# The sample's output projection with rounded y and its rest side by side, and the sample last but one

### What is the reference?

```python
ya = rms_norm(h, g_a) * silu(za)
yb = rms_norm(ob, g_b) * silu(zb)
y = concatenate([ya, yb], axis=-1) @ w_out      # 2048 x 1024
x_out = x + gate[:, None] * y
out = rms_norm(x_out, g_final)                  # y_prompt (1024 rows), y_sample (64 rows)
```

### What does the change do?

OUT_TILES puts the sample at position 7 and tile 7 at position 8. For the sample the rest of y is written into columns 64 to 127 of y_hi, beside the rounded part. Where k and a group of columns took three matmuls, the sample now takes two: one with 128 stationary columns (rounded y and rest together) against the rounded weights, whose results stand in PSUM partitions 0 to 63 and 64 to 127, and one with 64 columns against the rest of the weights. VectorE scales all 128 partitions, for which the norms of the sample are copied to partitions 64 to 127, and then copies partitions 64 to 127 to partitions 0 to 63 and adds them. The wait for the output buffer stands earlier in the sequence of each tile.

```diff
@@ -147,10 +147,18 @@
 
+OUT_TILES = (0, 1, 2, 3, 4, 5, 6, 8, 7)
 OUT_ORDER = [(0, 0), (1, 0), (2, 0), (3, 0), (0, 1), (1, 1)]
 for _t in range(4, NT):
     OUT_ORDER += [(_t, 0), (_t - 2, 1)]
 OUT_ORDER += [(NT - 2, 1), (NT - 1, 1)]
+
+
+def is_sample(t):
+
+    return OUT_TILES[t] == NT - 1
+
+
 WO_PASS = 4
 AHEAD = 2
 PT_TILES = AHEAD + 1
...
@@ -1016,9 +1025,10 @@
                     split_q(0)
             def split_y(e):
-                rows_ = tile_at(OUT_ORDER[e][0])[1]
+                rows_ = tile_at(OUT_TILES[OUT_ORDER[e][0]])[1]
                 pool.wait_ge(y_hi_done, e + 1)
-                pool.tensor_tensor(y_lo[:, e % 2, :, 0:rows_], y_raw[:, e % 2, :, 0:rows_],
+                rest = y_hi[:, e % 2, :, rows_:2 * rows_] if is_sample(OUT_ORDER[e][0]) else y_lo[:, e % 2, :, 0:rows_]
+                pool.tensor_tensor(rest, y_raw[:, e % 2, :, 0:rows_],
                                    f32(y_hi[:, e % 2, :, 0:rows_]), ALU.subtract).then_inc(y_lo_done, 1)
 
...
@@ -1697,11 +1707,21 @@
             def out_step_of(e, k):
                 t, half = OUT_ORDER[e]
-                rows_ = tile_at(t)[1]
+                rows_ = tile_at(OUT_TILES[t])[1]
                 wh, wl = (woa_hi, woa_lo) if half == 0 else (wob_hi, wob_lo)
                 b = 2 if e < INSIDE else 2 * ((e - INSIDE) % 4)
                 for q in range(2):
                     cols = slice(512 * q, 512 * (q + 1))
+                    if is_sample(t):
+
+                        for part in ((0, 1) if k == 0 else (1, 0)):
+                            if part == 0:
+                                x = nc.tensor.matmul(ps[:, b + q, :], y_hi[:, e % 2, k, :], wh[:, k, cols],
+                                                     start=(k == 0), stop=(k == KT - 1))
+                            else:
+                                x = nc.tensor.matmul(ps[0:rows_, b + q, :], y_hi[:, e % 2, k, 0:rows_], wl[:, k, cols],
+                                                     start=False, stop=False)
+                        continue
                     x = split3(k, y_hi[:, e % 2, k, 0:rows_], y_lo[:, e % 2, k, 0:rows_], wh[:, k, cols], wl[:, k, cols],
                                ps[0:rows_, b + q, :], k == 0, k == KT - 1)
                 return x
...
@@ -2213,6 +2233,7 @@
             dve.wait_ge(ssa_read, 2)
             inv_rms(2, ssq[:, 1, :], rstd[:, 1, :])
+            V.tensor_copy(rstd[T_SAMPLE:P, 1, NT - 1:NT], rstd[0:T_SAMPLE, 1, NT - 1:NT]).then_inc(pair_rows, 1)
 
             n0 = bias_at(2)
...
@@ -2240,11 +2261,12 @@
             def scale_first(t):
                 e = OUT_ORDER.index((t, 0))
-                r = slice(0, tile_at(t)[1])
+                r = slice(0, P)
+                i = OUT_TILES[t]
                 dve.wait_ge(proj_ready, e + 1)
                 if t >= 3:
                     dve.wait_ge(fin_sq, t - 2)
-                V.tensor_scalar(acc[t % 3][r, :], banks(e, r), rstd[r, 1, t:t + 1], None, ALU.mult).then_inc(a_scaled, 1)
+                V.tensor_scalar(acc[t % 3][r, :], banks(e, r), rstd[r, 1, i:i + 1], None, ALU.mult).then_inc(a_scaled, 1)
             def banks(e, r):
                 b = 2 if e < INSIDE else 2 * ((e - INSIDE) % 4)
...
@@ -2313,24 +2335,34 @@
             V.tensor_copy(ssq[0:T_SAMPLE, 2, 8:9], ps[0:T_SAMPLE, 6, 16:17]).then_inc(ssb_read, 1)
             dve.wait_ge(ssb_read, 2)
             inv_rms(3, ssq[:, 2, :], rstd[:, 2, :])
+            V.tensor_copy(rstd[T_SAMPLE:P, 2, NT - 1:NT], rstd[0:T_SAMPLE, 2, NT - 1:NT]).then_inc(pair_rows, 1)
+            dve.wait_ge(pair_rows, 2)
             for k in range(4, KT):
                 split_wob(k)
             dve.wait_ge(gf_in, 16)
             dve.wait_ge(grow_read, 2)
             for t in range(NT):
-                rows_ = tile_at(t)[1]
+                i = OUT_TILES[t]
+                rows_ = tile_at(i)[1]
                 r = slice(0, rows_)
                 e = OUT_ORDER.index((t, 1))
                 y, w = y_fin[r, t % 2, :], acc[t % 3][r, :]
+                both = acc[t % 3][:, :]
                 dve.wait_ge(proj_ready, e + 1)
                 dve.wait_ge(a_scaled, t + 1)
-                V.scalar_tensor_tensor(w, banks(e, r), rstd[r, 2, t:t + 1], w, ALU.mult, ALU.add).then_inc(out_step, 1)
+                V.scalar_tensor_tensor(both, banks(e, slice(0, P)), rstd[:, 2, i:i + 1], both, ALU.mult, ALU.add).then_inc(out_step, 1)
                 dve.wait_ge(out_step, 3 * t + 1)
-                V.tensor_tensor(w, w, gate_rows[r, 0 if t < NT - 1 else 1, :], ALU.mult).then_inc(out_step, 1)
+                if t >= 2:
+                    dve.wait_ge(y_out[t % 2], 16 * (t // 2))
+                if is_sample(t):
+
+                    V.tensor_copy(y, both[T_SAMPLE:P, :]).then_inc(pair_rows, 1)
+                    dve.wait_ge(pair_rows, 3)
+                    V.tensor_tensor(w, w, y, ALU.add).then_inc(pair_rows, 1)
+                    dve.wait_ge(pair_rows, 4)
+                V.tensor_tensor(w, w, gate_rows[r, 0 if i < NT - 1 else 1, :], ALU.mult).then_inc(out_step, 1)
                 dve.wait_ge(out_step, 3 * t + 2)
                 dve.wait_ge(xres_in[t % 2], 16 * (t // 2 + 1))
-                if t >= 2:
-                    dve.wait_ge(y_out[t % 2], 16 * (t // 2))
                 V.tensor_tensor(y, w, x_res[r, t % 2, :], ALU.add).then_inc(out_step, 1)
                 dve.wait_ge(fin_sq, t + 1)
                 inv_rms(4 + t, ssq[:, 0, :], rstd[:, 0, :], rows_, slice(t, t + 1))
```

More of the change, by code:

```diff
@@ L582, in build @@
     out_step = sem("out_step")
+    pair_rows = sem("pair_rows")
     fin_sq = sem("fin_sq")
@@ L813, in load_y @@
                 t, half = OUT_ORDER[e]
-                t0, rows_ = tile_at(t)
+                t0, rows_ = tile_at(OUT_TILES[t])
                 if e >= 2:
@@ L848, in load_x @@
             def load_x(t):
-                rows_ = tile_at(t)[1]
+                rows_ = tile_at(OUT_TILES[t])[1]
                 if t >= 2:
                     sp.wait_ge(out_step, 3 * (t - 1))
-                sp.dma_start(x_res[0:rows_, t % 2, :], row_slice(x_rows, t)).then_inc(xres_in[t % 2], 16)
+                sp.dma_start(x_res[0:rows_, t % 2, :], row_slice(x_rows, OUT_TILES[t])).then_inc(xres_in[t % 2], 16)
             def store_y(t):
-                rows_ = tile_at(t)[1]
+                rows_ = tile_at(OUT_TILES[t])[1]
                 sp.wait_ge(fin_done, t + 1)
-                sp.dma_start(row_slice(y_rows, t), y_fin[0:rows_, t % 2, :]).then_inc(y_out[t % 2], 16)
+                sp.dma_start(row_slice(y_rows, OUT_TILES[t]), y_fin[0:rows_, t % 2, :]).then_inc(y_out[t % 2], 16)
             def load_wob(k):
```

### What did one profiled run look like?

One profiled execution on the slowest core, in us unless ns is written; L12 is line 12 of the kernel. 1 busy time (PEld: TensorE's weight loads), 2 busy tenths in 40 slices (PEclk: granted clock), 3 DMA queues, 4 the chain that ended last, 5 costly groups with the idle time before them and its releaser, 6 DMA issues.

```text
span 1089.5 us, 15866 instructions
## 1 busy us (share of the span) xinstructions
PE 1004.8 (92%) x5658; PEld 901.9 (83%) x5658; DVE 755.4 (69%) x1687; ACT 511.1 (47%) x857; POOL 386.3 (35%) x247
## 2 busy tenths in 40 slices
PE   5989999999999999999999956988898789999995
PEld 3678999999989999999999955677776578888773
DVE  1677888999972669999989993666666426543345
ACT  4435666112224777777763116667776425111110
POOL 0223567211112455555566722343322323222120
PEclk9989999999999999999999988999999989999998
DMA  9612001322351222222235303244323327332221
GB/s 300 207 43 70 20 2 60 101 80 81 101 142 47 78 66 67 68 75 83 83 99 181 99 28 110 69 111 105 92 76 97 78 58 241 94 100 87 78 68 58
DMA packets 128283, 100.79 MB, mean 93 GB/s; under 512 B 12176, under 2 KB 119200, under 8 KB 128224
## 3 DMA queue, kind: packets, MB, share of 16 engines
q1 hardware_dynamic: 128224, 100.04, 31.1%
HBM read 74.04 MB, written 25.99 MB: 92 GB/s over the span
## 4 chain that ended last, share of the span: by engine, by line
PE 74%; DVE 11%; ACT 5%; issue 4%; DMA 2%; SPq 1%; POOL 1%; DVEq 0%; ACTq 0%
PE ps L589 22%; PE ps L590 21%; PE ps L591 21%; PE ps L1774 2%; DMA q_raw<-q_scratch 2%; PE ps L1504 2%; PE ps L1598 2%; DVE tie_rank L2133 2%; PE ps L1599 1%; PE ps L1489 1%; DVE bias L2064 1%; PE ps L1667 1%; DVE bias L2138 1%; DVE pt_lo L2273 1%; DVE tie_eq L2136 1%
## 5 line engine op out<-in xcount | busy, mean ns | idle before, releaser
L589 PE MATMUL ps<-h_hi,w_hi 128*128 128x364 f32 (+1 forms) x984 | 325.5, 331 | 4.8 <-DVE h_lo L1960 4.1
L590 PE MATMUL ps<-h_lo,w_hi 128*128 128x364 f32 (+1 forms) x984 | 324.4, 330 | 0.0
L591 PE MATMUL ps<-h_hi,w_lo 128*128 128x364 f32 (+1 forms) x984 | 324.1, 329 | 0.0
L2064 DVE TENSOR_SCALAR_CACHE_REDUCE bias<-scores,thr,pick 128x1024 bf16<-128x1024 f32 (+6 forms) x217 | 210.0, 968 | 0.0
L908 POOL TENSOR_TENSOR w_lo<-w_raw,w_hi 128x1024 fp32r<-128x1024 f32 (+1 forms) x41 | 100.1, 2443 | 297.5 <-ACT w_hi L1102 227.5
L589 PEld LDWEIGHTS ps<-h_hi,w_hi 128*128 128x128 f32 (+1 forms) x984 | 184.6, 188 | 7.1 <-issue 4.2
L590 PEld LDWEIGHTS ps<-h_lo,w_hi 128*128 128x128 f32 (+1 forms) x984 | 184.8, 188 | 2.0
L591 PEld LDWEIGHTS ps<-h_hi,w_lo 128*128 128x128 f32 (+1 forms) x984 | 184.6, 188 | 0.7
L1021 POOL TENSOR_TENSOR y_lo<-y_raw,y_hi 128x1024 fp32r<-128x1024 f32 (+1 forms) x18 | 41.7, 2319 | 125.6 <-ACT y_hi L1383 125.6
L1117 ACT ACTIVATE stage<-ps 128x364 f32<-128x364 f32 (+1 forms) x54 | 24.4, 473 | 113.6 <-PE ps L591 113.5
L1102 ACT ACTIVATE w_hi<-w_raw 128x1024 fp32r<-128x1024 f32 (+1 forms) x41 | 43.2, 1054 | 54.7 <-PE ps L591 52.5
(11 more groups left out here) (261 smaller groups left out, 2088.6 us busy)
## 6 DMA issues: line engine op xcount, KB each, us to landing
w_raw<-in_w_in SPq DMA_DIRECT2D x40, 512.0 KB, 4.6
w_mod_raw<-in_w_mod SPq DMA_DIRECT2D x8, 1024.0 KB, 12.6
y_raw<-y_scratch SPq DMA_DIRECT2D x16, 512.0 KB, 4.4
wo_raw<-in_w_out SPq DMA_DIRECT2D x10, 512.0 KB, 4.9
q_scratch<-stage SPq DMA_DIRECT2D x8, 546.0 KB, 3.6
y_scratch<-y_a SPq DMA_DIRECT2D x8, 546.0 KB, 3.6
zb_scratch<-stage SPq DMA_DIRECT2D x8, 546.0 KB, 3.8
x_in<-in_x_prompt SPq DMA_DIRECT2D x8, 512.0 KB, 8.1
```

Source lines behind the costliest of these rows:

```text
L589: nc.tensor.matmul(out, w_part_hi, x_hi, start=first, stop=False)
L590: nc.tensor.matmul(out, w_part_hi, x_lo, start=False, stop=False)
L591: return nc.tensor.matmul(out, w_part_lo, x_hi, start=False, stop=last)
L2064: counted[i] = choose(V.tensor_scalar(bias[0:r, bias_at(i):bias_at(i) + n], tile_scores(i), limit, start, op, ALU.add, accum_out=cell(coun ...
```

### What were the times without the change?

| what | value |
|---|---|
| time, median of 3 | 1088.55 us |
| the profiled execution's own time | 1091.28 us |
| span of that execution in the profile | 1089.5 us |
| PE busy, share of the span | 1004.8 us, 92% |
| DVE busy, share of the span | 755.4 us, 69% |
| granted TensorE clock, mean | 0.975 |
| PE busy from 1034.1 to 1045.2 us (clock 1.00) | 11.10 us |
| store of 128 rows of the output, 512 KB, issue to landing | 2.9 us |
| store of the sample's output, 256 KB, issue to landing | 2.9 us |

### Did it help?

Run time went down by 0.58%.

With the change the kernel takes 1082.47 us, the median of 6 runs (1079.58 to 1084.41), against 1088.59 us for the kernel before beside it: a ratio of 0.9942, with a 95% interval of 0.9923 to 0.9961, so some 4 to 8 us less. The predicted 1083.0 us lies 0.5 us from it.

A forecast was written before the change was run, and what follows sets the result against it. The prediction took TensorE to bound the kernel around the change: 7.4 us off its chain, less 1.2, 0.3 and 0.3 us, gave 5.6 us and 1083.0 us. The range was 1081.2 to 1085.0 us, with faster at 0.94.

The forecast's parts named there:

- 7.4 us off TensorE's work: In the sample's two projection halves on TensorE: 32 fewer matmuls at 0.23 us each take off 7.4 us.
- Its rival: On TensorE: weight loads of alternating width no longer hidden, about 0.19 us for each of 64 matmuls, 1095 us; slower had 0.03.
- 1.2 us back: At the end on VectorE: tile 7's closing chain starts 1.2 us late, 19.9 us of chains against 18.7 us.
- Tile 6's chain: VectorE's closing of tile 6: needs 9.84 us against a sample half of 7.5, so the sample's chain starts some 2.4 us late.
- The sample's chain: VectorE's closing of the sample: 10.1 us, the old 7.61 plus a copy and an addition of about 1.22 us each.
- 0.3 us off the gain for a last store of 512 KB instead of 256: At the end of the run: the last store, 512 KB and no longer 256, costs 0.3 us.
- another 0.3 us off for two small copies and waits: Two small copies and waits added by the change: cost 0.3 us.
- All three terms that were subtracted: Taken from the 7.4 us gain: 1.2 us for VectorE's late last chain, 0.3 for the last store, 0.3 for copies and waits.

### Why was the prediction right?

The two traces are compared over one stretch, from VectorE's step that adds tile 3's second half to the end of the span: 99.89 us before and 92.94 after. A chain below is VectorE's sequence of operations that closes a tile.

The main cause of the outcome: the projection of the sample takes 64 matmuls and no longer 96, at 0.23 us each, on the engine that bounds this part. From the start of the stretch to the start of TensorE's last matmul it is 88.33 us before and 81.01 after, 7.32 us less. With those 32 matmuls left out of the kernel before and nothing else changed, it was 80.97, and the time 1083.00 us beside 1089.83 (ratio 0.9944, 0.9920 to 0.9968). With the new order alone and all 96 matmuls it was 88.34, and the time did not move (ratio 0.9996, 0.9982 to 1.0011).

- **The prediction took 7.4 us off TensorE's work, 32 matmuls at 0.23 us: right.** 7.32 us were measured. The pitch stayed at 0.23 us: the sample's second half took 7.45 us for 32 matmuls that alternate between 128 and 64 stationary columns.
- **Its rival was that weight loads of alternating width come into the open, for 1095 us: this did not happen.** A half of the sample took 7.45 us with 128-column loads between the 64-column ones and 7.40 without them. Weight loads still lasted 188 ns (128 columns) and 134 (64 columns) in parallel with the matmuls. (At these lengths the 64 loads would have added 10.3 us, not the 12 that the rival was priced at.)
- **It gave 1.2 us back because VectorE, busy with the two chains before, starts the last one late: right in kind, too large by a factor of two.** The last chain starts 0.61 us later than before, relative to TensorE's last matmul. Tile 6's chain was sized rightly, 9.83 us (1047.65 to 1057.48) for 9.84. The sample's chain was put at 10.1 us and took 9.60 (1057.40 to 1067.00), because the copy of 64x1024 was priced like a product of that shape, 1.22 us, and took 0.69. Each chain also starts 0.08 us before the recorded end of the one before, so from start to start the two take 9.75 and 9.52 us. The lateness is what their sum, 19.27 us, exceeds a half of the sample plus a full one, 7.45 + 11.20 = 18.65 us: 0.62 us. With the sample last but two, so that one more full tile's half stands behind its chain, the lateness is gone and the stretch falls from 92.94 to 92.39 us.
- **It took 0.3 us off the gain for a last store of 512 KB instead of 256: the wrong sign.** From VectorE's end to the end of the span it is 3.51 us when the sample's 256 KB are stored last and 3.20 when 512 KB are. It is 3.19 to 3.25 in the three kernels that end on a full tile and 3.46 to 3.51 in the three that end on the sample. No row gave a larger store a larger price. The 2.9 us that the table before has for 512 KB is the median of three stores; in the DMA view of the whole run before, the median of all eight is 2.6:

```profile
out_y_prompt<-y_fin SPq DMA_DIRECT2D x8, 512.0 KB, 2.6
```

- **It took another 0.3 us off for two small copies and waits: nothing of it shows.** The second copy of the sample's norms, which stands ahead of the stretch, takes 0.15 us and falls into a wait for ScalarE, which shrinks from 0.90 to 0.71 us. With both copies in place and all 96 matmuls, the time did not move.

VectorE's timeline at that place before and then after, the copy being L2338:

```profile
914.07 0.17 DVE L1885 TENSOR_TENSOR rstd<-rstd,norm_t 128x9 f32<-128x9 f32 x1
915.13 1.23 DVE L2306 TENSOR_TENSOR wob_lo<-wob_raw,wob_hi 128x1024 fp32r<-128x1024 f32 x1 [0.90 <-ACT wob_hi L1446]
```

```profile
909.31 0.17 DVE L1905 TENSOR_TENSOR rstd<-rstd,norm_t 128x9 f32<-128x9 f32 x1
909.51 0.15 DVE L2338 COPY rstd<-rstd 64x1 f32<-64x1 f32 x1
910.37 1.23 DVE L2328 TENSOR_TENSOR wob_lo<-wob_raw,wob_hi 128x1024 fp32r<-128x1024 f32 x1 [0.71 <-ACT wob_hi L1456]
```

Put together the stretch loses 7.32 us on TensorE, gets 0.61 back on VectorE's lateness and 0.07 on the chain's length, and loses 0.31 at the store: 6.95 us, where 5.6 were predicted. All three terms that were subtracted were too large. The median moved by 6.1 us and its interval reaches from 4.2 to 8.4 us, which holds both sums; the times alone could not tell them apart. So the mechanism was right, but that 1083.0 us lies only 0.5 us from the measured 1082.47 is partly luck: the sum was 1.35 us short of the stretch, and the medians happened to differ by 0.8 us less than the stretch does.

What the new order is for also shows. With the two matmuls a step and the sample still last, the last chain was 9.60 us long and the stretch 94.68 us; with the sample last but one the last chain is tile 7's, 7.68 us, and the stretch 92.94 us.

### What carries over to other kernels?

A matmul that streams 512 columns took 0.23 us here whether 64 or 128 stationary columns were loaded, so two products of a half-filled tile that share the moving operand could ride in one; the sum across partitions then falls to another engine. Put that extra work where a full tile's work stands behind it: at the very end it cost 2.0 us, one place earlier 0.6, two places earlier nothing that shows. When a piece on the bounding engine gets shorter, compare it with the chains that it used to cover, here 9.75 + 9.52 us of VectorE against 7.45 + 11.20 us of TensorE.

### What did the runs show of the hardware?

- At the end of the run a store from 128 partitions was faster than one of half the size from 64 (elsewhere single stores of 512 KB took 2.6 to 3.0 us). The DMA view of the end before and of the end after, one row each (engine, operation, count, KB, us from issue to landing):

```profile
out_y_sample<-y_fin SPq DMA_DIRECT2D x1, 256.0 KB, 2.9
```

```profile
out_y_prompt<-y_fin SPq DMA_DIRECT2D x1, 512.0 KB, 2.6
```

  While the data moved, the profile's slices show 158 to 203 GB/s for the sample and up to 430 GB/s for the full tile. The Trainium skill, in "SBUF — State Buffer", section "Door 1: The DMA port swizzle", states that partitions 0 to 63 reach only 8 of 16 ports and half the bandwidth; the trace agrees: its highest rates, 203 and 430 GB/s, stand about one to two.
- A float32 copy in SBUF took 0.69 us where an addition of the same 64x1024 took 1.22. The Trainium skill, in "VectorE: DVE Perf Modes", section "The perf-mode tier table", gives a float32 copy in SBUF twice the rate of a two-input operation; the trace agrees in the main (1.8 times shorter), for a copy that moves data from partitions 64 to 127 to partitions 0 to 63.
- With the sample last but two, the same copy ran beside GpSimd's split of y (1046.16 to 1048.57 us) and took 2.83 us: it ended 0.54 us after GpSimd did. The Trainium skill, in "SBUF — State Buffer", section "Who interferes with whom", states that such a copy and GpSimd block each other for a whole instruction; the trace agrees. Another such meeting stands in the traces of the four kernels with the shorter half and in neither of the other two: after the change the step that scales tile 4 by its norm took 3.50 us (from 1015.53) and not 1.28, with GpSimd's next split beside it from 1015.55 to 1017.94 us. That cost nothing, as VectorE still waited 5.32 us for TensorE afterwards.
- The first halves of a full tile took 10.91 us (1025.34 to 1036.25 after the change) and the second halves 11.20, for 48 matmuls of the same shape at a granted clock of 1.00, the 2.4 GHz level. No run here says why.
